# Loading the compression weights and cached pages behind three modulation weight pieces, and compressing between the first modulation products

**Profile.** How to read it: one execution, slowest core, us unless ns; L and a number is a source line. 1 busy time by engine, 2 the same in 40 slices (tenths; PEclk the granted TensorE clock), 3 DMA queues, 4 the chain that set the end, 5 groups by cost and what they waited for, 6 DMA issues and landing times.

```text
span 2485.1 us, 18669 instructions
## 1 busy us (share of the span) xinstructions
PE 1283.5 (52%) x6785; PEld 706.3 (28%) x6785; DVE 1757.8 (71%) x2243; ACT 214.8 (9%) x559; POOL 1182.8 (48%) x686
## 2 busy tenths in 40 slices
PE   5799989895933552668959940000046566100001
PEld 3443434751413431554427910000012222000000
DVE  1010021178779978987668579999999997999897
ACT  3110032100011221220000100000000000000000
POOL 1000000012357644764315217688866765787783
PEclk9899989898975665557967965555566666555555
DMA  9979999579999989999998989999999999999997
GB/s 319 377 313 422 403 378 263 181 285 422 422 400 381 407 343 403 412 400 383 418 404 333 372 347 406 360 419 422 422 396 410 407 422 405 419 422 416 374 422 293
DMA packets 156677, 944.54 MB, mean 380 GB/s; under 512 B 18027, under 2 KB 31923, under 8 KB 52510
## 3 DMA queue, kind: packets, MB, share of 16 engines
q0 software_dynamic: 94784, 682.66, 67.4%
q1 hardware_dynamic: 61807, 260.74, 28.2%
HBM read 937.36 MB, written 10.26 MB: 381 GB/s over the span
## 4 chain that ended last, share of the span: by engine, by line
PE 30%; DMA 24%; DVE 20%; POOL 14%; issue 9%; ACT 1%; SPq 1%; POOLq 0%; DVEq 0%; ACTq 0%
DMA arena<-in_peer_u,arena 12%; POOL arena L670 10%; DVE arena L1981 8%; DMA arena<-in_peer_v,arena 7%; POOL arena L682 4%; PE PS L1429 4%; PE PS L1474 4%; PE PS L1451 3%; DMA arena<-in_w_ada 3%; PE PS L968 2%; DVE arena L2004 2%; PE PS L1169 2%; PE PS L1077 2%; DVE arena L2037 2%; DVE arena L2034 2%
## 5 line engine op out<-in xcount | busy, mean ns | idle before, releaser
L670 POOL DMA_INDIRECT arena<-in_peer_u,arena x256 | 466.8, 1823 | 424.8 <-DVE arena L1981 247.0
L1981 DVE CUSTOM_DVE_ANT_0 arena<-arena 128x2048 f32<-128x2048 f32 x256 | 581.1, 2288 | 118.5 <-DMA arena<-in_peer_u,arena 117.5
L2004 DVE SCALAR_TENSOR_TENSOR arena<-arena 128x2048 f32<-128x2048 f32 x226 | 531.1, 2350 | 108.2 <-DMA arena<-in_peer_v,arena 103.0
L670 POOL DMA_INDIRECT arena<-in_peer_v,arena x256 | 431.9, 1687 | 349.4 <-DVE arena L2004 215.0
L1474 PE MATMUL PS<-arena 128*128 128x512 f32 x240 | 186.0, 948 | 445.9 <-DMA arena<-in_peer_v,arena 445.9
L1474 PEld LDWEIGHTS PS<-arena 128*128 128x128 f32 x240 | 71.7, 314 | 560.5 <-issue 554.4
L1480 PE MATMUL PS<-arena 128*64 128x512 f32 x8 | 6.5, 986 | 344.9 <-DVEq L2047 344.9
L2037 DVE SCALAR_TENSOR_TENSOR arena<-arena 128x2048 f32<-128x2048 f32 x64 | 150.6, 2353 | 10.7 <-DMA arena<-in_peer_v,arena 4.9
L968 PE MATMUL PS<-arena 128*32 128x512 f32 x768 | 117.4, 710 | 69.5 <-DMA arena<-in_w_ada 66.2
L2034 DVE CUSTOM_DVE_ANT_0 arena<-arena 128x2048 f32<-128x2048 f32 x64 | 144.9, 2289 | 8.2 <-DMA arena<-in_peer_u,arena 6.5
L682 POOL DMA_INDIRECT arena<-in_peer_v,arena x64 | 126.4, 1975 | 39.0 <-issue 18.6
(11 more groups left out here) (341 smaller groups left out, 1860.5 us busy)
## 6 DMA issues: line engine op xcount, KB each, us to landing
arena<-in_w_ada SPq DMA_DIRECT2D x96, 1024.0 KB, 12.7
arena<-in_w_in SPq DMA_DIRECT2D x32, 1048.0 KB, 11.5
arena<-in_peer_wq SPq DMA_DIRECT2D x32, 1024.0 KB, 9.9
arena<-in_w_in SPq DMA_DIRECT2D x32, 768.0 KB, 12.2
arena<-in_w_out SPq DMA_DIRECT2D x24, 1024.0 KB, 25.0
arena<-in_w_out SPq DMA_DIRECT2D x16, 512.0 KB, 20.0
arena<-in_peer_u,arena POOLq DMA_INDIRECT x320, 13.9
arena<-in_peer_v,arena POOLq DMA_INDIRECT x320, 15.5
```

The source lines that it names most:

```text
L670: pool.indirect_dma_start(out=rows_ring[:, k % NROW, :], out_offset=None, in_=tables[kind], in_offset=bass.IndirectOffsetOnAxis(ap=ids[:, ...
L1981: V.tensor_tensor_reduce(out=buf, in0=buf, in1=h2(t), scale=1.0, scalar=0.0, op0=ALU.mult, op1=ALU.add, accum_out=dots[:, t, r:r + 1]).the ...
L2004: V.scalar_tensor_tensor(out=acc[t], in0=rows_ring[:, k % NROW, :], scalar=dots[:, t, r:r + 1], in1=acc[t], op0=ALU.mult, op1=ALU.add).the ...
```

**Timings so far.**

| what | before |
|---|---|
| time, median of 3 runs | 2484.28 us (2482.64 to 2489.61) |
| profiled execution | span 2485.1 us; the times of the three runs stand in the row above |
| TensorE busy | 1283.5 us (52%) |
| VectorE busy | 1757.8 us (71%) |
| ScalarE busy | 214.8 us (9%) |
| GpSimd busy | 1182.8 us (48%) |
| DMA, whole span | 944.54 MB, mean 380 GB/s |
| chain that ended last | PE 30%, DMA 24%, DVE 20%, POOL 14%, issue 9% |

**Reference program.**

```python
m = silu(c) @ w_ada + b_ada                 # adaLN: 6 chunks of 2048 columns, w_ada is 2048 x 12288
h = rms_norm(x, g_norm1) * (1 + m[1]) + m[0]
z = h @ w_in                                # q, three k/v pairs, gates, pooling input
# sample group: the compressed keys and values come from the cached pages
blk  = kv_rows[:, idx] + cmp_pe             # windows of 32 rows, stride 16
comp = einsum('bnlcgd,cglde->bncge', blk, w_cmp)
o    = sparse attention (compressed, selected, window) | causal pooling
x1 = x + m[2] * (o @ w_out)
h2 = rms_norm(x1, g_norm2) * (1 + m[4]) + m[3]
y  = x1 + m[5] * peer(h2)                   # 8 heads x 16 experts a row, gathered from peer_u and peer_v
```

**Change tried.** x moves into the slots 3 to 5 of the weights, so that only three pieces can be loaded ahead of it and the next wait until x is transposed (`s_xt`). The first half of w_cmp, four pages and the second half of w_cmp are loaded behind these three pieces; then come three pieces, four pages, two pieces, four pages, two pieces, four pages, and all the other pieces. TensorE's order follows: the pages are transposed in groups of 6, 4, 3 and 3 with two pieces between the groups, and the four blocks of the compression stand behind the pieces 10, 13, 16 and 19 of 32 rather than behind 20, 23, 26 and 29. ScalarE copies all sixteen pages out before it takes chunk 0.

```diff
--- before.py
+++ after.py
@@ -207,7 +207,7 @@
 
         hT0, hT12 = view(R_H, NK, 128), view(R_H + 2048, NK, 192)
         sq_junk = view(R_H + 2048, D)
-        X = view(R_X, TILES, D)
+        X = view(3 * SLOT, TILES, D)
         CT = view(R_X, 8, DB, 128)
         CTp = view(R_CT, 8, (TP + CMP_BLOCK) // 2)
         cin = view(39616, D)
@@ -500,18 +500,19 @@
             sp.dma_start(X[:, 0:2, :], I["x_prompt"][0].rearrange("(t p) d -> p t d", p=128)).then_inc(s_x, 16)
             sp.dma_start(X[0:TS, 2, :], xs).then_inc(s_x, 16)
             sp.dma_start(X[TS:128, 2, :], xs).then_inc(s_x, 16)
-            load(0, 6)
+            load(0, 3)
+            cmp_weights(0)
             sp.wait_ge(s_pt_in, 16)
             cmp_pages(0)
-            load(6, 10)
-            cmp_weights(0)
+            cmp_weights(1)
+            sp.wait_ge(s_xt, NK)
+            load(3, 6)
             cmp_pages(4)
-            load(10, 14)
+            load(6, 8)
             cmp_pages(8)
-            load(14, 18)
+            load(8, 10)
             cmp_pages(12)
-            cmp_weights(1)
-            load(18, n_start)
+            load(10, n_start)
 
 
             sp.wait_ge(s_skp, 1)
@@ -715,11 +716,9 @@
             def ct_out(m):
                 act.wait_ge(s_ct, m + 1)
                 A(CT[:, :, m // 2, (m % 2) * 64:(m % 2 + 1) * 64], PS[:, 2 + m % 4, :].rearrange("p (a b) -> p a b", a=8), copy).then_inc(s_ctc, 1)
-            for m in range(12):
+            for m in range(16):
                 ct_out(m)
             chunk_out(0)
-            for m in range(12, 16):
-                ct_out(m)
             chunk_out(1)
             act.wait_ge(s_m1c, 1)
             act.wait_ge(s_hA, NK // 2)
@@ -990,7 +989,7 @@
                 last = turn(PS[:, 0, c * 9:c * 9 + 9], cin[0:9, c * 128:(c + 1) * 128], ident[0:9, 0:9])
             last.then_inc(s_cps, 1)
             pe.wait_ge(s_cT, 1)
-            ada(0, 0, 4)
+            ada(0, 0, 3)
             pe.wait_ge(s_gain, 16 * 10)
             turn(PS[:, 1, 0:NK], g1_raw[0:NK, :], ident[0:NK, 0:NK])
             turn(PS[:, 1, 24:24 + 2 * NK], b1_raw[0:2 * NK, :], ident[0:2 * NK, 0:2 * NK])
@@ -999,7 +998,6 @@
             for i in range(HP):
                 last = turn(PS[:, 2 + i // 4, (i % 4) * 128:(i % 4 + 1) * 128], sk_raw[:, i, :], ident)
             last.then_inc(s_skp, 1)
-            ada(0, 4, 6)
             pe.wait_ge(s_xn, 3)
             pe.wait_ge(s_gTc, 1)
             pe.wait_ge(s_peA, 1)
@@ -1041,30 +1039,30 @@
                     last = mm(PS[:, 2 + j, o:o + 17], mod[rows, k, (c % 4) * 128:(c % 4 + 1) * 128], selF[rows, :], start=True, stop=True, tile_position=(32 * j, 0))
                 return last
             pe.wait_ge(s_skc, 1)
-            pages(0, 4)
-            ada(0, 6, 10)
-            pages(4, 8)
-            ada(0, 10, 14)
-            pages(8, 12)
-            ada(0, 14, 16)
-            ada(1, 0, 2)
-            pages(12, 16)
-            ada(1, 2, 4)
+            pages(0, 6)
+            ada(0, 3, 5)
+            pages(6, 10)
+            ada(0, 5, 7)
+            pages(10, 13)
+            ada(0, 7, 9)
+            pages(13, 16)
             pe.wait_ge(s_ctc, 16)
             pe.wait_ge(s_hA, NK // 2)
             pe.wait_ge(s_hD, NK // 2)
             pe.wait_ge(s_wc[0], 16)
+            ada(0, 9, 10)
             compress_sample(0, 0)
-            ada(1, 4, 7)
+            ada(0, 10, 13)
             compress_sample(0, 1).then_inc(s_cmp, 1)
-            ada(1, 7, 10)
+            ada(0, 13, 16)
+            pe.wait_ge(s_wc[1], 16)
+            compress_sample(1, 0)
+            ada(1, 0, 3)
+            compress_sample(1, 1).then_inc(s_cmp, 1)
+            ada(1, 3, 5)
             pe.wait_ge(s_adaC, 1)
             mod1(0)
-            pe.wait_ge(s_wc[1], 16)
-            compress_sample(1, 0)
-            ada(1, 10, 13)
-            compress_sample(1, 1).then_inc(s_cmp, 1)
-            ada(1, 13, 16)
+            ada(1, 5, 16)
             pe.wait_ge(s_adaC, 2)
             mod1(1).then_inc(s_m1, 1)
```

**Effect.** Change in run time: +0.25%.

| what | before | after |
|---|---|---|
| time, median of 16 runs each | 2484.12 us (2481.83 to 2490.58) | 2490.99 us (2483.91 to 2502.03) |
| ratio | | 1.0025, 95% interval 1.0014 to 1.0036 |
| span of the profiled execution | 2485.1 us | 2485.2 us |
| first projection starts | 153.70 us | 158.80 us |

The kernel became slower by 0.25%, some 6 to 7 us. The two profiled executions have the same span, but the spans of single executions scatter by several us, and so the medians decide. The opening is 5.1 us longer in the trace. Farther on in the chain of waits the lag is still 3.0 us at 1337.59 us (1334.55 before); the rest of that execution, the expert rows, ran a little quicker.

A forecast was written before the change was run, and what follows sets the result against it. The weight stream and TensorE's compression bound the opening, with nearly 13 us of transfer lost; about 9 us of stalls leave a gain of 3 to 4 us, projection near 150.5. Predicted 2480.5 us, 8 in 10 between 2472 and 2488.

The forecast's parts named there:

- the opening is a chain whose lag reaches the end: After the first w_in projection starts at 153.70 us, the rest runs as one chain, so a gain there should reach the end.
- the early blocks of the compression stop the stream at full slots: At the four blocks: a block with three pieces takes 10 us, the stream brings three in 7.7; six slots fill.
- 9 us of stops: Weight stream stalls behind the compression, about 9 us in all: 2 among the pages, the rest at the four blocks.
- The sum let the compression start near 85 us: Compression about 20 us earlier, near 85 us, since the pages no longer queue behind so many pieces.
- the way to the other side: Pages wait on four buffers in turn with pieces; compression near 100 us, projection near 166, time 2496 us; slower 0.12.
- The last piece was forecast to land at 143 us: End of the w_ada stream: near 134 us by the stream alone, near 143 with stalls; product ends near 145.

**Why the prediction was wrong.**

The prediction was a gain of 3 to 4 us, to 2480.5 us, in a range up to 2488; the kernel took 2490.99 us against 2484.12, ratio 1.0025 (1.0014 to 1.0036).

**The main cause.** One in-order queue issues weights and cached pages, and a page waits in it until TensorE has transposed the page four before it, because there are four page buffers. After the change pages stand in this queue ahead of weight pieces at a point where nothing else is in flight. The stream runs empty near 67 to 73 us and loses 4.6 us there. With eight page buffers instead of four, and the waits for them set to match, that hole was gone (0.3 us short) and no slowdown could be measured any more: 2484.93 us, ratio to the kernel before 1.0005 (0.9990 to 1.0020). With the blocks of the compression put back as well it was 1.0007 (0.9994 to 1.0020). The intervals of these two and of the changed kernel still overlap between 1.0014 and 1.0020, so the times alone do not settle it; the traces agree with them. One execution begins up to 2 us later than another, so the table counts from TensorE's product with the first piece of w_ada:

| kernel | that product starts | first block of the compression, from there | projection, from there |
|---|---|---|---|
| before | 23.50 us | 82.51 us | 130.20 us |
| changed | 22.49 us | 68.12 us | 136.31 us |
| changed, eight page buffers | 24.60 us | 63.04 us | 133.58 us |
| changed, blocks put back | 22.49 us | 88.45 us | 135.87 us |
| changed, blocks put back and eight page buffers | 23.35 us | 84.37 us | 131.66 us |

Four more page buffers bring the first block 5.1 us forward in one pair and 4.1 us in the other, and the projection 2.7 us (with 2.0 us lost again to a slower `mod1`) and 4.2 us. The hole is worth about its 4.6 us.

**That the opening is a chain whose lag reaches the end: right.** The kernel before with a projection made 5 us later took 1.0028 (1.0011 to 1.0045) of its time. Lag of this size, read in the trace as 158.80 us instead of 153.70, is the measured loss of 6 to 7 us.

**That the early blocks of the compression stop the stream at full slots: right, but too small.** The prediction had 9 us of stops in all, 2 among the pages and 7 at the blocks. The trace shows 4.6 among the pages and 3.9 + 2.4 + 2.4 + 2.0 = 10.7 at the blocks, 15.3 together. This sum is the step that failed. It is 6.3 us too small; a gain of 3.2 us at the projection (153.7 to 150.5) was forecast, and a loss of 5.1 came. For the blocks its own figures give more than it booked: 10 us a block with its pieces against 7.7 us for three pieces to arrive is 2.3 us, 9.2 for four blocks, and no reason stands for 7.

**The pages.** The sum let the compression start near 85 us; it started at 90.61. Page 10 had to wait until page 6 was transposed. On TensorE that stands behind the pages 4 and 5, which arrived at 61.47 us, and two pieces, and began at 68.09 us. Meanwhile the two pieces that come after page 11 in the queue could not be issued, though TensorE was done with the pieces before them in their slots by 68.16 us: they went out at 71.57 us. TensorE in turn idled 4.47 us, until 81.46 us, for page 12, which lay behind those two pieces. The wait goes round in a ring, queue on TensorE and TensorE on queue; the prediction allowed it only 2 us. It had named this as the way to the other side, with a start of the compression 15 us late, at 100 us; 5.6 us were enough. The Trainium skill, "DMA: Bandwidth & Descriptors", section "Anatomy of one DMA — SWDGE (gpsimd) path", says that the DMA engines do not wait on semaphores and that any such wait happens on the sequencer that issues. The trace agrees: the queue's 10.1 us of waits for transposes at pages are time in which nothing behind the page was issued.

**The blocks.** A smaller point went the other way from what one would read off the trace. The 10.7 us of stops at the full slots look like the larger loss, but when the blocks alone were put behind the pieces 20 to 29 these stops all but vanished (about 1 us was left) and the projection still started at 158.36 us, with a ratio of 1.0016 (1.0000 to 1.0032). The stream then ended near 138 us, and TensorE, which got its 20th piece late through the hole among the pages and started the blocks at 110.94 us instead of 106.01, set the end. So early blocks trade an idle stream at the end for a stopped one in the middle, and neither order gains; the hole among the pages delays both. With the hole closed and the blocks early the time was that of the kernel before within 0.2%: the stops at the blocks had used up the forecast gain of 3 to 4 us, and the page hole made a loss of it.

**What else stood in the sum.** The last piece was forecast to land at 143 us, and its product began at 151.5. Of the 8.5 us, 6.3 are the stops and 1.0 is the wait for x, below. Some 1.3 us are 0.56 MB of small loads by GpSimd (the first at 127.48 us after, at 145.33 before), which wait for the compression and now fall into the loaded stream; this is read from the traces, and no run took it alone.

**x in the weight slots.** The prediction had no term for the pieces that wait in the queue until x is transposed. In the changed kernel's trace x's transposes end at 48.1 us and the stream lacks 1.0 us at 50 to 52 us. In two other executions with x in the slots they ended at 50.3 and 52.4 us, and the stream lacked 1.7 and 2.7 us there. With x in its own place and six pieces ahead the projection started 1.4 us earlier, 2.2 us counted from the product with the first piece, in one execution. So this wait costs 1 to 3 us in a trace; what it adds to the changed kernel's median is open. With eight page buffers and x still in the slots the whole loss was at most 0.2%, the upper end of the interval.

**What to carry to other kernels.**

Where one in-order queue carries both a weight stream and tiles that wait for a small ring of buffers, every such tile is a gate for all that stands behind it: look for what is still in flight when the queue reaches it, and give the ring one more turn of buffers before moving the consumer. Moving work earlier on the consuming engine fills an idle stretch at the end only if the slots can hold what arrives meanwhile; six slots hold 15 us of this stream, and a block with its three pieces takes 10 us where three pieces arrive in 7.5. A hole in a stream is worth what the engine that ends last loses by it, so take each hole away alone before calling the largest one the cause.

**What the runs showed of the hardware.**

The same 16 transposes took 1.97 us in one execution and 3.67 us in another, in code that is the same up to there. TensorE's timeline of the changed kernel:

```profile
31.40 1.97 PE L999 MATMUL PS<-arena 128*128 128x128 f32 x16
```

And of the one with the blocks put back and four page buffers:

```profile
32.42 3.67 PE L999 MATMUL PS<-arena 128*128 128x128 f32 x16
```

The granted clock reads 1.00 in both stretches (31.0 to 33.4 and 32.4 to 36.1 us), so these rows do not show what made the difference. The product with the first piece of w_ada, too, began at 22.49 to 24.60 us in five kernels with the same loads up to there. With such differences the opening of one execution is good to some 2 us only, and an absolute start of one trace against another is no finer test.

Pieces that arrive one by one leave TensorE idle in between, and the stage behind them may then run at the lower clock. The stretch 149 to 160 us of the changed kernel (the granted clock is the third figure from the end):

```profile
149.00:160.00 11.00, 7.34 (x50) 3.54 (x51) 3.45 (x17) 2.44 (x6) 0.74 (x1) 0.66 0.75 264
```

And of the kernel with eight page buffers and early blocks:

```profile
149.00:160.00 11.00, 7.92 (x42) 5.25 (x35) 4.07 (x19) 3.05 (x8) 0.74 (x1) 0.50 0.92 357
```

In the second execution the clock stayed at 0.50, which is the level of 1.2 GHz, and `mod1` took 4.53 us instead of 2.53.

The w_cmp halves move at about 217 GB/s (the figures near 46 us in the DMA view after the change), where the pieces of w_ada move at 418. Their runs are 64 fp32 values, 256 bytes. The Trainium skill, "DMA: Bandwidth & Descriptors", section "Specifications", asks for transfers of at least 512 bytes for the full rate; the trace agrees, with about half the rate at half that size, though no run here changed the length of the runs. Both kernels load them once, so this cost is the same in both.
